# A GLU moved ahead of the last gate/up pair, GELU tile by tile, an earlier zero fill, and joined small additions in an S5 scan

## The edit

The GLU of each half, with the norm behind it, is put ahead of the last gate/up pair of its pass instead of ahead of the last down projection. The GELU of each S5 tile becomes a job of its own in slot 10 after the tile's start; the splits that follow the last tile are done four a slot in two slots rather than two a slot in four, and the low parts are made half by GpSimd and half by VectorE. The Toeplitz matrix's zeros are stored from a small zeroed row buffer in sixteen pieces, one in each of sixteen slots of pass (0, 0), instead of eight stores after the last mixer tile; the second part of the mixer tiles (`ms`) and the first load for the tables (`pl`) move one slot later. In the S5 scan of the second half two pairs of additions become one each, and in every slot VectorE evicts its groups ahead of `s5_back` rather than behind it.

```diff
         hp1, oa = plan(o_rest, ("hp1", [P, KD * 576], F32))
         hp = [hp0, hp1]
+        zrow, _ = plan(off_h + 2 * KD * 512 * 4, ("zrow", [P, 512], F32))
         o_pad, o_mst = off_h + 2 * KD * 512 * 4, off_x - 2 * 576 * 4
...
+        ZPARTS = 2 * GP // 4
         G, USES, SRC, SLOTS = [], {"a": 0, "v": 0}, [], []
...
         new_slot(at=some_steps())
+        zeros = [0]
         stage = dict(mix=None, glu=[None, None], f=[None, None], free=[0, 0], rms=[])
...
                 stage["mix"] = now + 6
                 for i in range(4):
-                    soon(2 + i, ms=[4 + 2 * i, 5 + 2 * i])
-                soon(5, pl=[0])
+                    soon(3 + i, ms=[4 + 2 * i, 5 + 2 * i])
+                soon(6, pl=[0])
                 for f in range(KD):
...
             if kind == "pair" and (layer, half, n) == (0, 1, 0):
                 assert stage["mix"] == -1 and not stage["rms"]
-            if kind == "down" and n == PARTS - 1 and (layer, half) in ((0, 1), (1, 0)):
+            if kind == "pair" and n == FT - 1 and (layer, half) in ((0, 1), (1, 0)):
                 h = layer
...
                 if (layer, half) == (0, 0):
                     work["at"] = some_steps()
+                    if zeros[0] < ZPARTS:
+                        work["zf"] = [zeros[0]]
+                        zeros[0] += 1
                 if kind == "down" and n == PARTS - 1:
...
                     soon(8, sz=[F])
                     soon(9, sg=[F])
+                    soon(10, yg=[F])
                     if F % KD == KD - 1:
-                        for i in range(4):
-                            soon(10 + i, ys=[KD * (F // KD) + 2 * i, KD * (F // KD) + 2 * i + 1])
+                        for i in range(2):
+                            soon(10 + i, ys=list(range(KD * (F // KD) + 4 * i, KD * (F // KD) + 4 * i + 4)))
                         stage["glu"][F // KD] = len(SLOTS) + 11
...
                         if i == 5:
                             x_load(sp, 1)
+                for g in S["zf"]:
+                    zero_store(sp, g)
                 for f in S["pst"]:
...
                 for F in S["sv"]:
                     s5_y_act(act, F)
+                for F in S["yg"]:
+                    gelu_act(act, F)
                 for i in S["ys"]:
...
         def mid_pool(pool):
             front_done(pool)
+            pre_zero(pool)
             for S in SLOTS:
...
                 for i in S["at"]:
                     at_pool(pool, i)
-                for f in S["pl"]:
-                    if f == 0:
-                        pre_zero(pool)
                 for i in S["ys"]:
-                    split_pool(pool, i)
+                    if i % 2 == 0:
+                        split_lo(pool, i)
                 for g in S["groups"]:
...
                 for F in S["sc"]:
                     s5_scan(dve, F)
+                for g in gs[cut2:]:
+                    evict_dve(dve, g)
                 for F in S["sd"]:
                     s5_back(dve, F)
-                for g in gs[cut2:]:
-                    evict_dve(dve, g)
                 for F in S["sg"]:
...
                             dve.wait_ge(sem("e_K"), 2 * KD)
                         elif f == 0:
-                            dve.wait_ge(sem("ys_lo"), KD)
+                            ys_split(dve, KD)
                             dve.wait_ge(sem("ys_hi"), KD)
                         out = hp[half][:, f * w:(f + 1) * w].rearrange("p (s n) -> p n s", s=L)[:, o // L:(o + n) // L, :]
                         xf, rf = (v.rearrange("p (n s) -> p n s", s=L) for v in (xf, rf))
                     row = (16, 8, 24)[k - 1] + f
                     dve.scalar_tensor_tensor(out, xf, cols[:, row:row + 1], rf, ALU.mult, ALU.mult).then_inc(sem("m_f"), 1)
+                for i in S["ys"]:
+                    if i % 2:
+                        split_lo(dve, i)
                 for _ in S["fin"]:
...
                             pe.wait_ge(sem("ms_lo"), 4 + j + 1)
                     elif kind == "sig" and m == 0:
-                        pe.wait_ge(sem("ys_lo"), 8 * half + j + 1)
+                        ys_split(pe, 8 * half + j + 1)
                     elif kind == "gate" and m == 0:
...
         dY = [nc.dram_tensor(f"dY{h}", [KD * P, HALF[h][1]], F32).ap() for h in range(2)]
+        def zero_store(sp, g):
+            if g == 0:
+                sp.wait_ge(sem("t_zero"), 1)
+            sp.dma_start(dT[:, 4 * g:4 * g + 4, :], zrow[:].rearrange("p (j n) -> p j n", j=4)).then_inc(sem("z_out"), 16)
+
         def pre_load(sp, f):
             if f == 0:
                 sp.wait_ge(sem("u_pv"), NU)
                 sp.wait_ge(sem("ms_lo"), 12)
-                sp.wait_ge(sem("t_zero"), 1)
-                for g in range(KD):
-                    sp.dma_start(dT[:, 8 * g:8 * g + 8, :], btp[:].rearrange("p j q n -> p (j q) n")).then_inc(sem("z_out"), 16)
             else:
...
             if f:
                 act.wait_ge(sem("bt_out"), 16 * f)
-            else:
-                act.wait_ge(sem("z_out"), 16 * KD)
             for b in range(2):
...
         def pre_zero(pool):
-            pool.wait_ge(sem("u_pv"), NU)
-            pool.memset(btp[:], 0.0).then_inc(sem("t_zero"), 1)
+            pool.memset(zrow[:], 0.0).then_inc(sem("t_zero"), 1)
         def pre_store(sp, f):
             sp.wait_ge(sem("e_BT"), 2 * f + 2)
             sp.dma_start(dBT[:, 4 * f:4 * f + 4, :, :], btp[:]).then_inc(sem("bt_out"), 16)
             sp.wait_ge(sem("e_K"), 2 * f + 2)
-            sp.wait_ge(sem("z_out"), 16 * KD)
+            sp.wait_ge(sem("z_out"), 16 * ZPARTS)
             for s in range(L):
...
             if h:
                 free(dve.memset(r84[:, :, 64:65], 0.0))
-                for x_, q in ((xr4, 0), (xi4, 1)):
-                    own(dve, dve.tensor_tensor(x_[:, :, 64:65], x_[:, :, 64:65], p4[:, 2 + q, js].unsqueeze(2), ALU.add))
+                own(dve, dve.tensor_tensor(both[:, :, :, 64], both[:, :, :, 64], p4[:, 2:4, js], ALU.add))
             free(dve.tensor_tensor(v1, xr, er_, ALU.mult))
...
             own(dve, dve.tensor_tensor(xi, w2, v3, ALU.subtract))
             if h:
-                for x_, q in ((xr4, 0), (xi4, 1)):
-                    own(dve, dve.tensor_tensor(x_[:, :, 0:1], x_[:, :, 0:1], carry[:, q, js].unsqueeze(2), ALU.add))
+                own(dve, dve.tensor_tensor(both[:, :, :, 0], both[:, :, :, 0], carry[:, :, js], ALU.add))
             free(dve.tensor_tensor_scan(w1, r8_, xr, 0.0, ALU.mult, ALU.add))
...
                 sp.dma_start(O[o].rearrange("o b g p -> (o b g p)").rearrange("(j q) -> j q", q=P), fout[0:GP, q, :]).then_inc(sem("fin_out"), 16)
+        def gelu_act(act, F):
+            h, f = divmod(F, KD)
+            w = HALF[h][1]
+            yt = hp[h][:, f * w:(f + 1) * w]
+            act.wait_ge(sem("y_f"), F + 1)
+            act.activation(yt, yt, GELU).then_inc(sem("y_g"), 1)
+
         def split_act(act, i):
             h, f = divmod(i, KD)
             w = HALF[h][1]
-            act.wait_ge(sem("y_f"), i + 1)
             if f == 0:
                 act.wait_ge(sem("s_Y"), KD * (h + 1))
                 for b in range(2):
                     act.wait_ge(sem(f"y_stored{b}"), 16 * L * 4 * (h + 1))
                 act.wait_ge(sem("s_sh"), KD * (h + 1))
             yt = hp[h][:, f * w:(f + 1) * w]
-            act.activation(yt, yt, GELU).then_inc(sem("y_g"), 1)
             act.wait_ge(sem("y_g"), i + 1)
             act.activation(hh[h][:, f * w:(f + 1) * w].rearrange("p (n s) -> p n s", s=L), yt.rearrange("p (s n) -> p n s", s=L), ACT.Copy
                            ).then_inc(sem("ys_hi"), 1)
-        def split_pool(pool, i):
+        def split_lo(eng, i):
             h, f = divmod(i, KD)
             w = HALF[h][1]
-            pool.wait_ge(sem("ys_hi"), i + 1)
+            eng.wait_ge(sem("ys_hi"), i + 1)
             hi = hh[h][:, f * w:(f + 1) * w].rearrange("p (n s) -> p n s", s=L)
             lo = hl[h][:, f * w:(f + 1) * w].rearrange("p (n s) -> p n s", s=L)
-            pool.tensor_tensor(lo, hp[h][:, f * w:(f + 1) * w].rearrange("p (s n) -> p n s", s=L), hi.bitcast(F32), ALU.subtract
-                               ).then_inc(sem("ys_lo"), 1)
+            eng.tensor_tensor(lo, hp[h][:, f * w:(f + 1) * w].rearrange("p (s n) -> p n s", s=L), hi.bitcast(F32), ALU.subtract
+                              ).then_inc(sem(("ys_lo", "ys_lov")[i % 2]), 1)
+
+        def ys_split(eng, count):
+
+            eng.wait_ge(sem("ys_lo"), (count + 1) // 2)
+            if count >= 2:
+                eng.wait_ge(sem("ys_lov"), count // 2)
```

(3 more changed lines are left out.)

## The program it belongs to

```python
def rmsnorm(x, g):
    xf = x.astype(jnp.float32)
    y = xf * lax.rsqrt(jnp.mean(xf * xf, axis=-1, keepdims=True) + RMS_EPS)
    return (y * g.astype(jnp.float32)).astype(x.dtype)

def swiglu(h, w_gate, w_up, w_down):
    return (jax.nn.silu(h @ w_gate) * (h @ w_up)) @ w_down
...
def s5_mixer(h, h0_re, h0_im, lam_re, lam_im, log_step, b_re, b_im, c_re, c_im, d_skip, w_glu):
    ...
    _, _, s_re, s_im = lax.associative_scan(_cplx_affine_combine, (a_re, a_im, x_re, x_im), axis=1)
    y = (jnp.einsum('gcp,blgp->blgc', c_re.astype(f32), s_re)
         - jnp.einsum('gcp,blgp->blgc', c_im.astype(f32), s_im))
    y = y.reshape(bsz, L, D_MODEL) + d_skip.astype(f32) * u
    gl = jax.nn.gelu(y).astype(h.dtype) @ w_glu
    ga, gb = jnp.split(gl, 2, axis=-1)
    out = (ga.astype(f32) * jax.nn.sigmoid(gb.astype(f32))).astype(h.dtype)
    return out, s_re[:, -1], s_im[:, -1]
...
    for layer in range(DEPTH):
        hp = rmsnorm(xp, norm_mix[layer])
        ...
        xp = xp + mp
        xp = xp + swiglu(rmsnorm(xp, norm_ffn[layer]), ffn_w_gate[layer], ffn_w_up[layer], ffn_w_down[layer])
```

## The kernel as it stood

| what | value |
|---|---|
| median of 3 runs | 2760.45 us (2757.17 to 2761.09) |
| profiled execution | 2757.78 us, span 2756.0 us |
| TensorE matmul busy | 2548.6 us, 92% |
| TensorE weight load busy | 2282.3 us, 83% |
| VectorE busy | 1233.8 us, 45% |
| ScalarE busy | 902.9 us, 33% |
| GpSimd busy | 1320.2 us, 48% |
| mean granted TensorE clock | 0.958 of full speed |

### Its profile

How to read it: one execution, slowest core, us unless ns; L and a number is a source line. 1 busy time by engine, 2 the same in 40 slices (tenths; PEclk the granted TensorE clock), 3 DMA queues, 4 the chain that set the end, 5 groups by cost and what they waited for, 6 DMA issues and landing times.

```text
span 2756.0 us, 39356 instructions
## 1 busy us (share of the span) xinstructions
PE 2548.6 (92%) x15914; PEld 2282.3 (83%) x15914; DVE 1233.8 (45%) x2066; ACT 902.9 (33%) x1331; POOL 1320.2 (48%) x848
## 2 busy tenths in 40 slices
PE   6998849989998789999999999799999998999998
PEld 4898847667776778899999997677777897999998
DVE  3696637675562142264545422644544213322233
ACT  3422226665562232221211143322121524222123
POOL 2555524564454454643434365644443656444444
PEclk8999969989999899999999999899999998999999
DMA  4315665323423545244444333345454321322222
GB/s 123 106 60 195 239 204 133 88 58 97 114 66 118 192 146 170 86 139 137 117 138 124 110 89 100 110 129 146 135 147 115 97 82 57 108 91 78 82 81 73
DMA packets 412579, 322.45 MB, mean 117 GB/s; under 512 B 86432, under 2 KB 370016, under 8 KB 411248
## 3 DMA queue, kind: packets, MB, share of 16 engines
q1 hardware_dynamic: 405312, 292.07, 36.2%
q0 software_dynamic: 5936, 26.69, 2.5%
q10 hardware_dynamic: 1152, 1.18, 0.1%
HBM read 258.78 MB, written 61.10 MB: 116 GB/s over the span
## 4 chain that ended last, share of the span: by engine, by line
PE 71%; DVE 15%; DMA 4%; POOL 4%; issue 3%; ACT 1%; SPq 1%; DVEq 0%; POOLq 0%; ACTq 0%
PE ps L252 21%; PE ps L253 20%; PE ps L254 20%; PE ps L746 3%; PE ps L758 2%; PE ps L1589 1%; PE ps L1585 1%; DMA mst<-mT 1%; DVE xx L1668 1%; DVE fb L1264 1%; POOL wlo L246 1%; DVE nf L1333 1%; PE ps L738 1%; DVE vw L1690 1%; DVE vw L1670 1%
## 5 line engine op out<-in xcount | busy, mean ns | idle before, releaser
L246 POOL TENSOR_TENSOR wlo<-raw,whi 128x1024 fp32r<-128x1024 f32 x332 | 803.8, 2425 | 709.2 <-ACT whi L242 708.0
L242 ACT ACTIVATE whi<-raw 128x1024 fp32r<-128x1024 f32 x332 | 346.2, 1052 | 651.1 <-PE ps L254 469.5
L252 PE MATMUL ps<-hB,whi 128*128 128x320 f32 (+1 forms) x1792 | 537.4, 300 | 6.0 <-POOL lB L1251 4.1
L253 PE MATMUL ps<-lB,whi 128*128 128x320 f32 (+1 forms) x1792 | 534.3, 298 | 0.0
L254 PE MATMUL ps<-hB,wlo 128*128 128x320 f32 (+1 forms) x1792 | 534.1, 298 | 0.0
L1264 DVE TENSOR_TENSOR fb<-ps,ab 128x512 f32<-128x512 f32 (+2 forms) x156 | 83.5, 535 | 804.1 <-PE ps L254 713.1
L252 PE MATMUL ps<-rh,whi 128*128 128x512 f32 (+2 forms) x1056 | 361.9, 343 | 50.9 <-DVE xB L1276 15.7
L252 PE MATMUL ps<-hA,whi 128*128 128x512 f32 x896 | 359.6, 401 | 7.2 <-POOL wlo L246 3.8
L253 PE MATMUL ps<-rl,whi 128*128 128x512 f32 (+2 forms) x1056 | 352.5, 334 | 0.0
L253 PE MATMUL ps<-lA,whi 128*128 128x512 f32 x896 | 352.4, 393 | 0.0
L254 PE MATMUL ps<-hA,wlo 128*128 128x512 f32 x896 | 352.0, 393 | 0.0
(11 more groups left out here) (308 smaller groups left out, 3938.0 us busy)
## 6 DMA issues: line engine op xcount, KB each, us to landing
raw<-in_ffn_w_gate SPq DMA_DIRECT2D x88, 512.0 KB, 4.0
raw<-in_ffn_w_up SPq DMA_DIRECT2D x88, 512.0 KB, 3.8
raw<-in_ffn_w_down SPq DMA_DIRECT2D x88, 512.0 KB, 3.3
raw<-in_ssm_w_glu SPq DMA_DIRECT2D x32, 512.0 KB, 4.0
raw<-in_ab_w_in SPq DMA_DIRECT2D x20, 512.0 KB, 4.5
raw<-in_ab_w_out SPq DMA_DIRECT2D x16, 512.0 KB, 4.3
bt<-dBT SPq DMA_DIRECT2D x16, 512.0 KB, 5.2
tm<-dT SPq DMA_DIRECT2D x16, 512.0 KB, 4.3
```

The source lines that it names most:

```text
L242: act.activation(whi[:, slot(t), :], raw[:, t % 2, :], ACT.Copy).then_inc(sem("w_hi"), 1)
L246: pool.tensor_tensor(wlo[:, slot(t), :], raw[:, t % 2, :], whi[:, slot(t), :].bitcast(F32), ALU.subtract).then_inc(sem("w_lo"), 1)
L252: pe.matmul(out, wh, rh, start=first, stop=False)
L253: pe.matmul(out, wh, rl, start=False, stop=False)
```

## Timing with the edit

Slower: a run takes 3.2% more time than it did.

| kernel | median | ratio to before (95% interval) |
|---|---|---|
| before | 2759.22 us | 1 |
| changed | 2848.39 us | 1.0323 (1.031 to 1.0336) |

The change makes the kernel slower by 3.2%, some 89 us (medians of four runs each). The forecast was 2730 us. In the profiled executions the span grew from 2756.0 to 2847.7 us. TensorE's busy time grew from 2548.6 to 2575.0 us at the same number of matmuls, and its idle time from 207.4 to 272.7 us (span less busy).

The account below looks back on a forecast made before the run. TensorE, busy 92% of the span, was taken to bound the kernel, so only its waits and the slower clock counted: 2760.45 - 7 - 18 - 11 + 6 = 2730 us, 8 times in 10 between 2712 and 2747 us.

Parts of the forecast that it names:

- the wait of 15.2 us for `fb`: Second half's scans: joined additions and eviction ahead of `s5_back` take most of TensorE's eight waits for `fb` away, 11 us.
- The way to the other side: Sixteen turns: `s5_back` behind eviction delivers states late; with split stalls and table loads, 2770 us; slower by over 0.2%: 0.03.
- The zero fill: After the last mixer tile: earlier load of `br`, on which TensorE waits, gains 5 us plus 2 us of clock: 7 us.
- The norm behind the GLU: Behind each GLU: a gate/up pair fills TensorE's idle time, gaining 12 us idle and 6 us slow clock: 18 us.
- a second GLU that starts too early: Second GLU starts a pair earlier while GpSimd still makes low parts; TensorE waits some 5 us, a loss.
- The additions: Second half's scans: joined additions, with the eviction ahead of `s5_back`, cut the `fb` waits, 11 us for both together.
- The GELU one by one: GELUs of the S5 tiles done one by one add table loads on ScalarE, which has slack: 1 us lost.

## Afterwards

### Why the prediction was wrong

**The cause.** VectorE now evicts TensorE's up groups first and then does `s5_back`, the last part of an S5 turn, which makes the states from the scan. That order alone turned a gain into the loss. With only this order put back the changed kernel took 2744.5 us instead of 2848.4 us; with only this order changed, the old kernel took 2898.2 us instead of 2760.3 us. In each of sixteen S5 turns TensorE waits 5.2 to 6.6 us until VectorE frees the bank of a down group, 86.0 us in all. Before, the turns had 3.0 us of such waits and 15.2 us for `fb`. Behind a wait TensorE runs at the lower clock for a while: for some 3 us in one turn, for some 12 us in another. The turns of the first half come every 51.3 us instead of every 45.0 us ((1601.23 - 1242.34) / 7 against (1551.85 - 1237.12) / 7), those of the second every 47.9 us instead of 41.9 us ((2208.47 - 1873.46) / 7 against (2114.31 - 1820.77) / 7). Eight of each make 98 us. Against the changed kernel with the old order, TensorE is idle 68.4 us longer and busy 38.2 us longer.

**The step that failed.** The forecast took the order as a gain: the wait of 15.2 us for `fb` would mostly go, worth 11 us together with the joined additions. It did go. But I asked only which eviction now comes sooner, not which comes later: the down groups behind `s5_back` fill the three banks much faster than gate and up groups do. Two things make VectorE late for them, as the traces show.

In the first eight turns it is a wait. `s5_back` used to run right behind the scan, in time in which VectorE now waits 1.59 and 2.44 us for TensorE's up groups. It also became 0.6 us longer (5.3 instead of 4.7 us). From the start of the second scan instruction to the first down eviction it is 12.8 us (1332.72 to 1345.54) instead of 8.1 us (1275.87 to 1283.94), and TensorE waits 5.2 us instead of 0.4.

In the last eight turns VectorE waits for nothing between scan and `s5_back`; there it is GpSimd. The eviction ahead of `s5_back` writes `rh`, and at that GpSimd starts on `rl` and then on a slab. Two multiplies of `s5_back` (1.55 and 2.61 us instead of 0.45 us each) last until 0.3 us after a GpSimd instruction, and `s5_back` takes 6.5 instead of 3.2 us. The first down eviction comes 9.2 us (1910.66 to 1919.83) instead of 5.9 us (1900.87 to 1906.79) after the start of the second scan instruction. These 3.3 us are just what the wait grew by, from 1.9 us (for `fb`) to 5.2 us a turn. The forecast did not count with a longer `s5_back`. No run took the two parts asunder, but with the GELUs in a row again `s5_back` became 2.1 us longer, and TensorE's waits grew from 5.2 to 7.3 us.

**The way to the other side.** I named `s5_back` as the danger, but by late states, and with 2770 us. The place was right, the mechanism and the size were wrong. With the evictions left in place and the mark that the states are there raised nearly as late as in the changed kernel (17.3 us after the scan's start in one turn, against 18.1), the kernel took 2759.5 us, the same as before.

**The zero fill.** I counted 5 us of idle time and 2 us of clock. Before, the load of `br` was issued at 913.63 us; in the changed kernel GpSimd and SyncE show:

```profile
908.05 2.77 POOL L1232 TENSOR_TENSOR lB<-mst,hB 128x576 fp32r<-128x576 f32 x2 [5.42 <-ACT hB L1160]
```

```profile
910.89 0.32 SPq L1464 DMA_DIRECT2D br<-dB  x1
```

The load follows the last mixer tile at once, 2.7 us earlier in absolute time, or 5.7 us when the 3.0 us are taken off by which this profile runs late there (a slab's low part at 848.13 us, before at 845.13). Yet TensorE's wait for it is 15.4 us, as before 15.7, because TensorE comes to it earlier: its waits for slabs ahead of it fell from 9.0 to 4.9 us. So the idle time of the stretch fell by 4.4 us, near the sum. In the whole kernel little of this is seen: old order, old GLU place and all the rest of the change gain 6.0 us, the joined additions among it.

**The norm behind the GLU.** I counted 18 us, and 5 us against it for a second GLU that starts too early. The place of the GLU is worth 9.8 us (2744.5 against 2754.3 us). The idle time that I wanted to remove did not go: new waits came in, 4.7 and 7.8 us for the low part of the last pair, which GpSimd makes behind norm tiles, and TensorE's idle time over the span is 204.3 against 201.5 us. The gain stands in shorter busy time, 2536.8 against 2547.9 us: around the two GLUs TensorE spent 42.4 instead of 58.7 us at the lower clock. So of the sum's two parts the 12 us of idle time did not come, and the 6 us of slow clock did, with some 8 us. The feared wait of 5 us for the GLU's inputs was 0.5 us.

**The additions.** Two of the second half's additions took 1.11 and 2.31 us, the joined one 1.13 us; the other joined one takes 2.25 us where two took 2.45 us. With the order put back, the `fb` waits fall only from 15.2 to 12.1 us, 0.4 us a turn. The additions are of 128x4 elements, and their length was not work: the one of 2.31 us began at 1892.90 us, just behind the start of a GpSimd split (1892.81 us, 2.39 us long), and ended with it. In the changed kernel the multiply that comes next takes 2.59 instead of 0.46 us in the same way. From the scan's start to the mark of the states it is 13.1 us with the additions joined and the old order, before 13.5 us. What I had put on both parts together was mostly the order's.

**The GELU one by one.** I counted 1 us against it for its table loads. In the changed kernel it saves 22 us instead: with the GELUs in a row again, that kernel took 2870.6 us. ScalarE stands 124.5 us in waits for VectorE, and so keeps GpSimd away from `s5_back` in part: with the GELUs in a row one more multiply takes 2.6 instead of 0.4 us in fourteen of the sixteen turns. This is only worth something where `s5_back` is in TensorE's way.

### What to carry to other kernels

When a side job moves on an engine that also frees matmul banks, look at the groups that TensorE does next and at how fast they fill the banks: a job of 5 us hides behind long groups and stalls short ones. Look also at what the job will then run beside: behind an eviction that sets GpSimd going, a job of 3.2 us took 6.5 us. Before you count the length of a tiny instruction as a gain, see whether it is work or a wait for another engine. A small wait that repeats (eight times 1.9 us) may be the cheap end of a trade; work out what the same job would delay at its new place before you count the wait as a gain. A stall of some 5 us costs its own length and the slower clock behind it: here 68 us of idle time and 38 us of longer busy time.

### What the runs showed of the hardware

A VectorE multiply of two SBUF tiles of 128x288 took 0.45 us beside an idle GpSimd and 2.61 us when a GpSimd subtraction of 128x1024 (2.4 us alone) had begun just before. It ended 0.3 us after the GpSimd instruction. An addition of only 128x4 elements in SBUF, begun 0.09 us behind such a subtraction, took 2.31 us. The Trainium skill (SBUF — State Buffer, SBUF: two separate sides) describes the port pair of VectorE and GpSimd as "an **exclusive lock**, not a bandwidth split"; these durations agree. I had not expected that the moment at which ScalarE feeds GpSimd would set VectorE's time in this way: 22 us of the kernel hung on it.
